# Two layers of a hybrid attention backbone: transposed head pairs, two-tile scores, normalised probabilities and stationary values in the attention stage

## The chip, the cores and the metric

The kernel runs on one core of a Trainium2 chip. The metric is the device time of one execution, in microseconds (us); the time before is the median of three runs. One execution was also recorded by the hardware profiler, and all rows below come from it. PE is the matrix engine, DVE the vector engine, ACT the scalar engine, POOL the GpSimd engine, SP the engine whose queue starts most DMAs.

## The reference, cut to what matters

Two groups of 128 tokens (a prompt, t = 0, and a sample, t = 1) go through two layers. In each layer a projection gives queries, keys and values of three families of heads: A (6 query heads on 2 key/value heads, with a sink, that is, one more logit per head that takes part in the softmax but has no value), B (4 heads, for the sample with a bias of its position) and C (6 latent heads: query width 64 + 32, keys and values made from a latent of 128 columns, the 32 rotary columns shared by the heads). Prompt tokens see the 128 prompt tokens; sample tokens see the 128 sample tokens and 128 cached ones.

```
def dense_attention(q, k, v, scale, sink=None):
    ...
        s = jnp.einsum('bqhd,bkhd->bhqk', qi, k, preferred_element_type=jnp.float32) * scale
        ...
            p = softmax_f32(jnp.concatenate([s, s_sink], axis=-1))[..., :-1]
        return jnp.einsum('bhqk,bkhd->bqhd', p.astype(v.dtype), v)
...
    kv = (ckv_n @ p['c_w_ukv']).reshape(B, N, C_HEADS, C_NOPE + C_V)
    k_nope, v = kv[..., :C_NOPE], kv[..., C_NOPE:]
...
    x = x + g1 * (o @ p['w_out'])
```

Behind it stands, in each layer, a mixture of 64 experts with a router. All data are float32.

## The kernel before, in words

Every engine has its own program, written out by hand, and engines wait for one another by counting semaphores (S["prob"], S["p_t"] and so on). The order of each engine's instructions is the order of the code; nothing is reordered. Per layer: input projection (L722), latent transposes (L738, L744), latent projections (L757, L765), head transposes (L787), the attention groups (L842 to L880), output projection (L910), router, twenty expert steps and more.

**Weights.** A ring of four slots holds the weights; SP's program starts each load as soon as the slot's earlier content has been used. In order: input weights, parts of the modulation weights (w_ada), output weights, then the first 12 expert chunks of 1 MB (L479 to L491). The first six of these come when the last modulation parts have been used, the other six when the output projection has ended; between them, when all weighted values are done, the shared expert's weights go into the buffer of the queries (L486).

**Modulation.** The layer's later modulation is computed in parts (ada_part, L676) put between the attention groups at the indices in ada_at (L276): in layer 0 behind groups 2, 4, 5 and 7, 8, 9, in layer 1 behind 4, 6, 8. A part has two or three k of four matmuls each, which use four strips of 32 columns of the array. When the three parts of a third are done, DVE copies the result (ada_copy), PE transposes it (ada_turn, L687), DVE adds the bias (ada_add).

**Latents.** Queries of C are 8 multiplications of 288 columns (L757). Keys and values of C are 6 of 384 columns with tokens in the partitions (L765); DVE copies them apart, the keys into kc (L1453), the values into vc (L1454), the shared rotary columns six times per tile into kc (L1456).

**Head transposes.** The scores need queries and keys with the head dimension in the partitions. head_set (L774) transposes four heads into one bank of PSUM, 13 times: nine sets of keys (three tiles of 128 keys, 12 heads), four of the prompt's queries. DVE and ACT take turns to copy them out (copy_heads, L399). The sample's four sets come later (below).

**Groups.** There are twelve groups (L354): four of four heads for the prompt (one key tile), eight of two heads for the sample (two key tiles), so that each fills 512 columns. For group n, PE computes the scores (scores, L796) into bank n % 2; DVE adds the bias (L1473), takes the maximum (L1474) and the smaller of it and the sink (L1475); ACT takes the exponentials, with their sums, into pr (L1205); PE transposes the four 128x128 tiles of pr (probs_by_key, L811); ACT copies them into pt (key_copy, L1213); PE multiplies them with the values (weighted_values, L817): pt is stationary, 64 value columns move, and the result has the query tokens in the partitions. In PE's loop (L844) the transposes of group n are followed by the scores of group n + 2 and the values of group n - 1. The probabilities are not normalised here.

**Between the token groups.** At n = 3 PE finishes the prompt's values, computes the row of the shift (shift_row, L832), transposes the sample's queries (L859 to L866), and only then starts the scores of groups 4 and 5. DVE's finish (L1478) adds the sinks' exponentials to the sums, takes the reciprocal and scales the result into wide (L1487).

**Tail.** After group 11 DVE does the same for the sample, PE transposes the output of both token groups (L882 to L886), DVE and ACT copy it into ht (L1511, L1233), and the output projection starts.

## Time and profile before

| what | value |
|---|---|
| median of 3 runs | 1440.59 us |
| lowest and highest run | 1434.4, 1447.52 us |
| the profiled execution, its own time | 1435.69 us |
| its span, first to last instruction | 1433.9 us |
| PE busy | 1251.2 us, 87% |
| DVE busy | 299.1 us, 21% |
| ACT busy | 183.4 us, 13% |
| DMA, mean over the span | 345 GB/s |

The profiled execution has a time of its own, 1.8 us more than its span. Busy shares are means over stages that are bound by different things: in the expert stages the DMA moves about 420 GB/s in most slices of the page, in the attention stages less. A matmul in float32 shows as two records, a transpose as one. The granted clock of PE (PEclk) is given as a share of 2.4 GHz; 0.50 is 1.2 GHz. In a timeline row stand the start, the length of the merged records, the engine, the line, the operation, and in brackets how long the engine had been idle and what ended that.

### The profile page before, as it was taken

The numbers are of one execution on the slowest core, as the hardware profiler recorded it, in microseconds if no ns is written. First come the engines' busy times: TensorE is split into PE (matmuls) and PEld (weight loads), VectorE is DVE, ScalarE is ACT, GpSimd is POOL, SyncE is SP. The second block draws the span as 40 slices with busy tenths as digits, with TensorE's granted clock in tenths as the row PEclk, the third lists the DMA queues.
The fourth block names the chain that finished last, engine by engine and source line by source line (L and its number), as shares of the span: only waits on it lengthen the run. The fifth ranks groups of instructions, "written<-read, shape, count | busy, mean of one in ns | idle before, by whom it ended". The sixth has DMA issues, their size and how long they took to land.

```text
span 1433.9 us, 22869 instructions
## 1 busy us (share of the span) xinstructions
PE 1251.2 (87%) x9590; PEld 844.3 (59%) x9590; DVE 299.1 (21%) x834; ACT 183.4 (13%) x444; POOL 58.0 (4%) x95
## 2 busy tenths in 40 slices
PE   5898997988998998987789889798899899898774
PEld 3346586655574765655444668665558566665543
DVE  0125224121310110110021522412131111111003
ACT  1003311100010110100010331111001011011001
POOL 2210005000000000000000000100000000000000
PEclk9899998999998999998989999899999999999986
DMA  9587747899998999999946753689999899999990
GB/s 358 199 330 310 270 189 285 333 422 422 409 393 356 420 421 421 420 421 420 421 186 244 304 199 124 260 319 422 421 401 393 367 421 420 420 421 421 421 380 30
DMA packets 75019, 494.47 MB, mean 345 GB/s; under 512 B 8532, under 2 KB 12904, under 8 KB 19368
## 3 DMA queue, kind: packets, MB, share of 16 engines
q1 hardware_dynamic: 71480, 484.26, 82.9%
q0 software_dynamic: 3440, 8.77, 1.9%
q8 instruction: 76, 1.25, 0.4%
q14 instruction: 23, 0.19, 0.0%
HBM read 490.69 MB, written 2.50 MB: 344 GB/s over the span
## 4 chain that ended last, share of the span: by engine, by line
PE 41%; issue 35%; DMA 15%; DVE 5%; POOL 1%; SPq 1%; ACT 1%; DVEq 0%; ACTq 0%; POOLq 0%
DMA ring<-in_exp_w_down 9%; PE ps L722 7%; PE ps L1048 7%; PE ps L1076 5%; DMA ring<-in_exp_w_up 4%; PE ps L910 4%; PE ps L1011 4%; PE ps L1095 3%; PE ps L683 3%; DMA ring<-in_w_ada 2%; PE ps L807 1%; PE ps L827 1%; PE ps L964 1%; PE ps L814 1%; PE ps L787 1%
## 5 line engine op out<-in xcount | busy, mean ns | idle before, releaser
L1048 PE MATMUL ps<-ring,kt_buf 128*32 128x256 f32 (+2 forms) x4096 | 334.4, 418 | 79.7 <-DMA ring<-in_exp_w_up 71.9
L1048 PEld LDWEIGHTS ps<-ring,kt_buf 128*32 128x32 f32 (+2 forms) x4096 | 203.7, 128 | 204.9 <-issue 127.3
L1011 PE MATMUL ps<-kt_buf,z 128*128 128x128 f32 x1408 | 179.9, 282 | 1.4 <-DVE kt_buf L1589 1.4
L1011 PEld LDWEIGHTS ps<-kt_buf,z 128*128 128x128 f32 x1408 | 169.4, 196 | 15.8 <-issue 14.4
L1076 PE MATMUL ps<-ring,kt_buf 128*32 128x512 f32 (+1 forms) x1024 | 159.5, 616 | 18.1 <-DMA ring<-in_exp_w_down 18.1
L1095 PE MATMUL ps<-kt_buf 128*128 128x256 f32 x672 | 155.9, 385 | 0.0
L1095 PEld LDWEIGHTS ps<-kt_buf 128*128 128x128 f32 x672 | 124.5, 190 | 48.6 <-issue 19.1
L722 PE MATMUL ps<-ring,ht 128*128 128x456 f32 x256 | 101.5, 560 | 3.9 <-DVE ht L1325 3.9
L1076 PEld LDWEIGHTS ps<-ring,kt_buf 128*32 128x32 f32 (+1 forms) x1024 | 45.2, 121 | 93.3 <-issue 90.0
L1695 DVE SCALAR_TENSOR_TENSOR kt_buf<-kt_buf,ps 128x256 f32<-128x256 f32 x42 | 17.7, 421 | 322.4 <-ACT kt_buf L1256 322.4
L722 PEld LDWEIGHTS ps<-ring,ht 128*128 128x128 f32 x256 | 49.8, 195 | 55.5 <-issue 50.2
L1262 ACT ACTIVATE kt_buf<-ps 128x512 f32<-128x512 f32 x42 | 25.1, 597 | 339.8 <-PE ps L1063 339.8
L1700 DVE TENSOR_TENSOR kt_buf<-kt_buf,ps 128x256 f32<-128x256 f32 x42 | 17.7, 421 | 218.1 <-PE ps L1048 211.6
L910 PE MATMUL ps<-ht,ring 128*128 128x256 f32 x256 | 58.4, 382 | 2.8 <-DVE ht L1511 2.8
L1709 DVE COPY kt_buf<-ps 128x512 f32<-128x512 f32 x42 | 29.0, 691 | 152.0 <-PE ps L1076 152.0
L683 PE MATMUL ps<-ring,csilu 128*32 128x512 f32 x384 | 51.6, 677 | 4.8 <-DMA ring<-in_w_ada 3.7
L910 PEld LDWEIGHTS ps<-ht,ring 128*128 128x128 f32 x256 | 47.6, 190 | 9.3 <-DVE ht L1511 3.4
L1256 ACT ACTIVATE kt_buf<-ps 128x256 f32<-128x256 f32 x42 | 16.1, 383 | 268.6 <-PE ps L1048 268.6
L1624 DVE COPY kt_buf<-ps 128x512 f32<-128x512 f32 x44 | 30.4, 691 | 84.9 <-PE ps L1011 84.9
L1266 ACT ACTIVATE kt_buf<-ps 128x512 f32<-128x512 f32 x42 | 25.1, 597 | 157.0 <-PE ps L1076 157.0
L1249 ACT ACTIVATE kt_buf<-ps 128x512 f32<-128x512 f32 x44 | 26.3, 597 | 92.0 <-PE ps L1011 92.0
L1205 ACT ACTIVATE heads<-ps,nmax 128x128 f32<-128x128 f32 (+1 forms) x64 | 26.1, 424 | 53.0 <-DVE nmax L1475 53.0
(277 smaller groups left out, 856.5 us busy)
## 6 DMA issues: line engine op xcount, KB each, us to landing
ring<-in_exp_w_gate SPq DMA_DIRECT2D x128, 1024.0 KB, 16.9
ring<-in_exp_w_up SPq DMA_DIRECT2D x128, 1024.0 KB, 19.1
ring<-in_exp_w_down SPq DMA_DIRECT2D x128, 1024.0 KB, 19.3
ring<-in_w_ada SPq DMA_DIRECT2D x12, 3072.0 KB, 13.0
ring<-in_w_ada SPq DMA_DIRECT2D x6, 2048.0 KB, 14.1
ring<-in_w_in SPq DMA_DIRECT2D x6, 1824.0 KB, 15.5
ring<-in_w_out SPq DMA_DIRECT2D x4, 2048.0 KB, 9.1
ring<-in_w_in SPq DMA_DIRECT2D x4, 912.0 KB, 7.3
```

Of the source, the lines that this page charges most:

```text
L683: last = pe.matmul(ps[32 * q:32 * q + 32, 7, :], csilu[:, k, :], ring[:, slots[l][ent], o:o + 512], start=(k == 0), stop=(k == KD - 1))
L722: last = pe.matmul(ps[:, 4 * t + n, 0:NZ], ht[:, k, t * T:(t + 1) * T], ring[:, slots[l][("in", i)], o:o + NZ], start=(k == 0), stop=(k == ...
L910: last = pe.matmul(ps[:, 4 + c % 4, (c // 4) * 256:(c // 4) * 256 + 256], w, ht[:, k, :], start=(k == 0), stop=(k == KD - 1))
L1011: last = pe.matmul(ps[:, 4 + b, (c % 4) * P:(c % 4 + 1) * P], h2[:, t, c * P:(c + 1) * P], pick[:, t, :], start=(t == 0), stop=(t == NG - 1))
L1048: last = pe.matmul(ps[w * e:w * (e + 1), b, 0:DE], xg[:, k, w * e:w * (e + 1)], half_of(chunk_of(l, load_of(part, i, e)))[:, k, :], start= ...
L1076: last = pe.matmul(ps[w * e:w * (e + 1), 4 + b, :], sa[:, 256 + k * P + w * e:256 + k * P + w * (e + 1)], down_of(chunk_of(l, load_of("dow ...
L1095: last = pe.matmul(xview[:, c, :], ysb[:, c * P:(c + 1) * P], sa[:, 0:NG * T], start=(i == 0 and c % 2 == 0), stop=True, skip_group_check= ...
L1205: last = act.activation(pr[:, n % 2, j * w:(j + 1) * w], ps[:, n % 2, j * w:(j + 1) * w], ACT.Exp, bias=nmax[:, h0 + j:h0 + j + 1], accum_ ...
L1249: act.activation(xg[:, 4:8, :].rearrange("p a b -> p (a b)"), ps[:, 5, :], ACT.Copy)\
L1262: act.activation(sa[:], ps[:, 7, :], ACT.Copy).then_inc(S["sa"], 1)
L1624: dve.tensor_copy(xg[:, 0:4, :].rearrange("p a b -> p (a b)"), ps[:, 4, :]).then_inc(S["xga"], 1)
L1709: dve.tensor_copy(ysb[:, 0:512], ps[:, 4, :]).then_inc(S["ya"], 1)
```

## The change

- **Order of heads.** TURN lists the 16 heads in pairs of an even and an odd one; groups run over places in this list. The last eight places of the sample's groups come in the order 8, 12, 10, 14.
- **Pairs.** The input projection's query columns of A are stored so that one slice of 128 columns holds two heads (move_z copies them in two pieces). A pair is transposed at once into 128 partitions; ten sets (one of the rotary keys, three of keys, three of A and B queries, three of C queries) take the place of 13 + 4, all ahead of the groups.
- **Latent keys** are made transposed: 6 multiplications with 64 weight columns each and 384 moving ones; ACT copies them. The values are 3 multiplications. The rotary columns are transposed once per tile and copied for the six heads by DVE.
- **Scores** of a sample head over both key tiles are one multiplication of 256 columns.
- **Normalising** is done on the probabilities, per group, by DVE, ahead of their transposes; the sinks' exponentials belong to each group.
- **Values** are stationary (64 columns), the transposed probabilities move (128 columns); the result comes out transposed, even heads in partitions 0 to 63, odd ones in 64 to 127, and is copied into ht half by half. The transposes of the output, wide and finish go.
- ada_add comes one group later; the sums of PE's, ACT's and DVE's waits follow.

```diff
+PAIRS = A_GROUP + B_H // 2
+QSLOTS, KSLOTS = PAIRS + C_H, 1 + B_H // 2 + C_H
+TURN = (0, 1, 2, 11, 3, 4, 5, 10, 6, 13, 8, 15, 7, 12, 9, 14)
 ...
-        score_groups = [(0, h, 4) for h in range(0, NH, 4)] + [(1, h, 2) for h in range(0, NH, 2)]
+        score_groups = [(0, i, 4) for i in range(0, NH, 4)] + [(1, i, 2) for i in (0, 2, 4, 6, 8, 12, 10, 14)]
         NSG = len(score_groups)
 
-        def key_head(h):
-            return h // A_GROUP if h < A_H else h - A_H + A_KV
+        def has_sink(n):
+            t, h0, nh = score_groups[n]
+            return any(h < A_H for h in TURN[h0:h0 + nh])
 ...
+        head_sets = [("kr", 0)] + [("k", i) for i in range(KEYT)] + [("q", a) for a in range(0, PAIRS, 2)] + \
+            [("c", h) for h in range(0, C_H, 2)]
+        NHS = len(head_sets)
+        QK_D, QK_A = (NHS + 1) // 2, NHS // 2
 ...
+            if kind == "kr":
+                dst = kt[CN:CD, :, 1 + B_H // 2:, :]
+                src = ps[CN:CD, bank, 0:KEYT * T].rearrange("p (i n) -> p i n", i=KEYT).unsqueeze(2)\
+                    .to_broadcast([CR, KEYT, C_H, T])
 ...
+                by_head = w_ukv[:].rearrange("p (h s d) -> p h s d", s=2, d=HD)
                 for i in range(KEYT):
-                    b = 2 * i
-                    if i:
-                        pe.wait_ge(S["qkv_c"], 5 * l + i)
-                    for n in range(2):
-                        last = pe.matmul(ps[:, b + n, 0:384], ckvt[:, i, :], w_ukv[:, n * 384:(n + 1) * 384],
-                                         start=True, stop=True)
-                    last.then_inc(S["qkv_mm"], 1)
+                    pe.matmul(ps[:, (0, 1, 6)[i], 0:C_H * HD].rearrange("p (h d) -> p h d", d=HD), ckvt[:, i, :],
+                              by_head[:, :, 1, :], start=True, stop=True).then_inc(S["v_mm"], 1)
+                for c in range(C_H):
+                    if c in (0, 2):
+                        pe.wait_ge(S["qc_c"], 2 * l + c // 2 + 1)
+                    if c >= 4:
+                        pe.wait_ge(S["v_c"], 3 * l + c - 3)
+                    pe.matmul(ps[0:CN, (c + 2) % 6, 0:KEYT * T], by_head[:, c, 0, :],
+                              ckvt[:].rearrange("p i n -> p (i n)"), start=True, stop=True).then_inc(S["kn_mm"], 1)
 ...
+                        at, q, k = place_of(TURN[h0 + j])
+                        w = len(tiles) * T
+                        last = pe.matmul(ps[:, b, j * w:(j + 1) * w].rearrange("p (i n) -> p i n", n=T), qt[at, q, t, :],
+                                         kt[at, tiles[0]:tiles[-1] + 1, k, :], start=True, stop=True)
 ...
-                    pe.wait_ge(S["prob"], NSG * l + n + 1)
+                    pe.wait_ge(S["norm"], NSG * l + n + 1)
 ...
-                        pe.wait_ge(S["o"], 2 * l + 1)
-                    for j in range(nh):
-                        h = h0 + j
-                        for m, i in enumerate(tiles):
+                        pe.wait_ge(S["ot_d"], 2 * l + 1)
+                    if n == 5:
+                        pe.wait_ge(S["ot_a"], 2 * l + 1)
+                    for m, i in enumerate(tiles):
+                        for j in range(nh):
+                            h = TURN[h0 + j]
                             o = (j * len(tiles) + m) * T
-                            last = pe.matmul(ps[:, 4 + h // 8, (h % 8) * HD:(h % 8 + 1) * HD],
-                                             pt[:, n % 2, o:o + T], value_of(h, i),
+                            last = pe.matmul(ps[HD * (h % 2):HD * (h % 2 + 1), 4 + h // 8, h // 2 % 4 * T:(h // 2 % 4 + 1) * T],
+                                             value_of(h, i), pt[:, n % 2, o:o + T],
                                              start=(m == 0), stop=(m == len(tiles) - 1))
 ...
                     probs_by_key(n)
-                    if n + 2 < 4:
+                    if n + 2 < NSG:
                         scores(n + 2)
-                    if n >= 1 and n != 4:
-                        weighted_values(n - 1)
                     if n == 3:
-                        weighted_values(3)
                         pe.wait_ge(S["ada_add"], ada_first[l] + 1)
                         shift_row()
-                        for m in range(4):
-                            kind, i, h0 = q_sets[1][m]
-                            if m == 3:
-                                pe.wait_ge(S["qk_d"], QK_D * l + QK_D0 + 1)
-                            for j in range(4):
-                                last = pe.transpose(ps[0:dim_of(h0 + j), Q1_BANK[m], j * T:(j + 1) * T],
-                                                    query_of(h0 + j, i), ident)
-                            last.then_inc(S["qk_t"], 1)
-                        pe.wait_ge(S["qk_d"], QK_D * (l + 1))
-                        pe.wait_ge(S["qk_a"], QK_A * (l + 1))
-                        scores(4)
-                        scores(5)
-                    if n >= 4 and n + 2 < NSG:
-                        scores(n + 2)
+                    if n >= 1:
+                        weighted_values(n - 1)
 ...
-                for t in range(NG):
-                    pe.wait_ge(S["o"], 2 * l + t + 1)
-                    for c in range(KD):
-                        last = pe.transpose(xview[:, c, t * T:(t + 1) * T], wide[:, t, c * P:(c + 1) * P], ident)
-                last.then_inc(S["o_t"], 1)
-                pe.wait_ge(S["ot_c"], 2 * l + 2)
+                pe.wait_ge(S["ot_d"], 2 * l + 2)
 ...
+                        if (c, k) == (0, 4):
+                            pe.wait_ge(S["ot_a"], 2 * l + 2)
 ...
                 for n in range(NSG):
                     if n == 4:
-                        key_copy(3)
-                        act.wait_ge(S["esum"], 2 * l + 1)
-                        act.activation(esink[:], esink[:], ACT.Exp).then_inc(S["esink"], 1)
                         act.wait_ge(S["row_t"], l + 1)
-                        act.activation(row16, ps[0:16, 3, 0:P], ACT.Copy)
-                        act.activation(row1, ps[0:1, 3, P:2 * P], ACT.Copy).then_inc(S["row_c"], 1)
-                        for m in range(1, 4, 2):
-                            act.wait_ge(S["qk_t"], QK_T * l + NKQ + m + 1)
-                            copy_heads(act, sets, NKQ + m, Q1_BANK[m], True)
+                        act.activation(row16, ps[0:16, 6, 0:P], ACT.Copy)
+                        act.activation(row1, ps[0:1, 6, P:2 * P], ACT.Copy).then_inc(S["row_c"], 1)
                     probs(n)
-                    if n >= 1 and n != 4:
+                    if n >= 1:
                         key_copy(n - 1)
+                    if n == 5:
+                        act.wait_ge(S["pv"], NSG * l + 4)
+                        act.activation(ht[:, 4:8, 0:T], ps[:, 5, :].rearrange("p (c n) -> p c n", n=T), ACT.Copy)\
+                            .then_inc(S["ot_a"], 1)
                 key_copy(NSG - 1)
-                act.wait_ge(S["esum"], 2 * l + 2)
-                act.activation(esink[:], esink[:], ACT.Exp).then_inc(S["esink"], 1)
-                act.wait_ge(S["o_t"], l + 1)
-                act.activation(ht[:, 4:8, :], xview[:, 4:8, :], ACT.Copy).then_inc(S["ot_c"], 1)
+                act.wait_ge(S["pv"], NSG * (l + 1))
+                act.activation(ht[:, 4:8, T:2 * T], ps[:, 5, :].rearrange("p (c n) -> p c n", n=T), ACT.Copy)\
+                    .then_inc(S["ot_a"], 1)
 ...
+                    if n == 0:
+                        dve.tensor_copy(z[:, t, 0:O_KA].rearrange("p (a j d) -> p a j d", j=A_KV, d=HD),
+                                        ps[:, 4 * t, 0:O_KA].rearrange("p (j a d) -> p a j d", j=A_KV, d=HD))
+                    lo = O_KA if n == 0 else n * NZ
+                    dve.tensor_copy(z[:, t, lo:(n + 1) * NZ], ps[:, 4 * t + n, lo - n * NZ:NZ]).then_inc(S["z_d"], 1)
 ...
+                    for j in range(nh):
+                        h = TURN[h0 + j]
+                        if t == 1 and A_H <= h < A_H + B_H:
+                            then(dve.tensor_tensor(b[:, j, 0:T], b[:, j, 0:T], bias_b[:, h - A_H, :], ALU.add))
+                    at = slice(h0, h0 + nh)
+                    if not has_sink(n):
+                        dve.tensor_reduce(nmax[:, at], b, AX.X, ALU.max, negate=True).then_inc(S["nmax"], 1)
+                        return
+                    then(dve.tensor_reduce(nmax[:, at], b, AX.X, ALU.max, negate=True))
+                    then(dve.tensor_tensor(nmax[:, at], nmax[:, at], nsink[:, at], ALU.min))
+                    dve.tensor_tensor(esink[:, at], sink[:, at], nmax[:, at], ALU.add).then_inc(S["nmax"], 1)
 ...
+                def normalise(n):
+                    t, h0, nh = score_groups[n]
+                    at = slice(h0, h0 + nh)
+                    dve.wait_ge(S["prob"], NSG * l + n + 1)
+                    if has_sink(n):
+                        then(dve.tensor_tensor(sums[:, at], sums[:, at], esink[:, at], ALU.add))
+                    then(dve.reciprocal(rden[:, at], sums[:, at]))
+                    p = pr[:, n % 2, :].rearrange("p (h w) -> p h w", h=nh)
+                    dve.tensor_tensor(p, p, rden[:, at].unsqueeze(2).to_broadcast([P, nh, 512 // nh]), ALU.mult)\
+                        .then_inc(S["norm"], 1)
+                def values_out(t):
+                    dve.wait_ge(S["pv"], NSG * l + (4 if t == 0 else 10))
+                    dve.tensor_copy(ht[:, 0:4, t * T:(t + 1) * T], ps[:, 4, :].rearrange("p (c n) -> p c n", n=T))\
+                        .then_inc(S["ot_d"], 1)
 ...
                 for n in range(NSG):
-                    if n == 4:
-                        finish(0)
-                        for m in range(0, 4, 2):
-                            dve.wait_ge(S["qk_t"], QK_T * l + NKQ + m + 1)
-                            copy_heads(dve, sets, NKQ + m, Q1_BANK[m], False)
                     maxima(n)
+                    if n:
+                        normalise(n - 1)
+                    if n == 5:
+                        values_out(0)
                     if n == 5:
                         dve.wait_ge(S["shr_mm"], l + 1)
                         dve.tensor_copy(shr[:], ps[:, 6, 0:NG * E]).then_inc(S["shr"], 1)
                     for i, at in enumerate(ada_at[l]):
                         if n == at[-1] + 1:
                             ada_copy(ada_first[l] + 1 + i)
-                        if n == at[-1] + 2:
+                        if n == at[-1] + 3:
 ...
+                normalise(NSG - 1)
+                values_out(1)
+                for i, at in enumerate(ada_at[l]):
+                    if at[-1] + 3 >= NSG:
+                        ada_add(ada_first[l] + 1 + i)
```

## Rows read from the trace of the kernel before

**Rows 1.** Waits of SP's DMA queue, 60 to 260 us: us in total, times, longest.

```profile
SPq L455 <- PE ps L683: 53.6, 5, 22.2
...
SPq L474 <- PE ps L910: 32.5, 1, 32.5
```

**Rows 2.** Windows: start:end, length, busy us (instructions) by engine, PEclk, DMA, GB/s.

```profile
113.80:120.40 6.60, 5.85 (x52) 5.59 (x52) 5.38 (x9) 3.71 (x9) 0.00 (x0) 1.00 1.02 423
121.02:186.91 65.89, 59.17 (x444) 43.11 (x443) 19.13 (x45) 22.97 (x83) 1.08 (x2) 0.87 0.71 279
182.10:185.40 3.30, 3.30 (x17) 2.95 (x15) 1.22 (x1) 0.00 (x0) 0.00 (x0) 0.50 1.02 430
185.60:186.90 1.30, 0.00 (x0) 0.00 (x0) 1.26 (x2) 0.99 (x1) 0.00 (x0) 1.00 1.00 422
186.90:221.00 34.10, 34.09 (x184) 30.65 (x184) 8.44 (x32) 3.06 (x8) 0.00 (x0) 1.00 0.29 103
810.72:867.25 56.53, 48.60 (x377) 37.87 (x376) 18.54 (x43) 22.97 (x83) 1.07 (x2) 0.91 0.53 210
...
831.00:838.50 7.50, 7.44 (x37) 3.42 (x37) 0.00 (x0) 1.52 (x6) 0.00 (x0) 0.57 0.00 0
```

**Rows 3.** Timeline of PE, layer 1: S(0), T(0), T(3), T(4), T(11), the output projection.

```profile
810.72 2.05 PE L807 MATMUL ps<-kt_buf,heads 64*128 64x128 f32 x16
814.39 0.66 PE L814 MATMUL ps<-tbl,heads 128*128 128x128 f32 x4 [1.63 <-ACT heads L1205]
...
820.73 0.66 PE L814 MATMUL ps<-tbl,heads 128*128 128x128 f32 x4 [0.29 <-ACT heads L1205]
...
831.06 1.11 PE L814 MATMUL ps<-tbl,heads 128*128 128x128 f32 x4 [1.14 <-ACT heads L1205]
...
859.98 0.66 PE L814 MATMUL ps<-tbl,heads 128*128 128x128 f32 x4 [2.13 <-ACT heads L1205]
...
867.25 5.02 PE L910 MATMUL ps<-ht,ring 128*128 128x256 f32 x22 [1.39 <-DVE ht L1511]
```

**Rows 4.** The same of layer 0: S(0), T(0), T(4), T(11), the output projection.

```profile
121.02 2.05 PE L807 MATMUL ps<-kt_buf,heads 64*128 64x128 f32 x16
124.69 1.12 PE L814 MATMUL ps<-tbl,heads 128*128 128x128 f32 x4 [1.63 <-ACT heads L1205]
...
145.93 0.66 PE L814 MATMUL ps<-tbl,heads 128*128 128x128 f32 x4 [1.14 <-ACT heads L1205]
...
177.69 0.65 PE L814 MATMUL ps<-tbl,heads 128*128 128x128 f32 x4 [1.23 <-ACT heads L1205]
...
186.91 3.29 PE L910 MATMUL ps<-ht,ring 128*128 128x256 f32 x14 [1.39 <-DVE ht L1511]
```

**Rows 5.** Timeline of PE, layer 1: shift_row, a modulation part, S(8), a modulation part.

```profile
823.25 1.95 PE L838 MATMUL ps<-w_router,modl 128*1 128x64 f32 x32
...
834.11 4.45 PE L683 MATMUL ps<-ring,csilu 128*32 128x512 f32 x24
...
842.84 1.16 PE L807 MATMUL ps<-kt_buf,heads 64*128 64x128 f32 x8
843.92 2.78 PE L683 MATMUL ps<-ring,csilu 128*32 128x512 f32 x24
```

**Rows 6.** Timeline of DVE: an SBUF operation of 512 columns, the maximum of group 8, a reciprocal.

```profile
97.80 0.68 DVE L1414 TENSOR_TENSOR bias_b<-bias_b,tbl 128x512 f32<-128x512 f32 x1
...
844.03 0.43 DVE L1473 TENSOR_TENSOR ps<-ps,bias_b 128x256 f32<-128x256 f32 x1 [1.16 <-PE ps L807]
844.50 0.69 DVE L1474 TENSOR_REDUCE nmax<-ps 128x2 f32<-128x512 f32 x1
...
861.62 0.25 DVE L1485 RECIPROCAL rden<-sums 128x16 f32<-128x16 f32 x1
```

**Rows 7.** Timeline of ACT, layer 1: a copy of the shift's row, an exponential of the sample.

```profile
825.24 0.27 ACT L1221 ACTIVATE rdiag<-ps 16x128 f32<-16x128 f32 x1 [3.12 <-PE ps L838]
...
842.91 0.47 ACT L1205 ACTIVATE heads<-ps,nmax 128x256 f32<-128x256 f32 x1 [1.28 <-DVE nmax L1475]
```

218 lines of the change are left out of this document (101 added, 117 removed).

## The prediction, made before the change was run

> **What bounds the kernel now.** I read the page first: the two expert stages, which are most of the span, move about 420 GB/s and wait for weights; the change does not touch them. It touches the attention stage of each layer, between the latent projections and the output projection. So the question is whether time saved there survives. In the waits of the DMA queue, the expert loads of layer 0 wait 32.5 us for the output projection (L910), and the loads of the modulation weights 53.6 us for their matmuls (L683) [rows 1]. The reader is to see that in both the DMA waits for PE, not PE for the DMA; during the output projection the DMA engines are busy for 0.29 of the time [rows 2]. A microsecond won or lost in attention therefore moves everything behind it and counts fully; I found no load that would come late if attention were up to 10 us shorter.
>
> Then the timeline of PE, cut at a few marks [rows 3, 4]. I call T(n) the four transposes of the probabilities of group n (L814), S(n) its scores (L807), W(n) its weighted values (L827), and "turn" the time from one T to the next. From the first S to the first L910 it took 56.53 us in layer 1 and 65.89 in layer 0. In layer 1: S(0) to T(0) 3.67, T(0) to T(3) 6.34, T(3) to T(4) 10.33, T(4) to T(11) 28.92, T(11) to L910 7.27. In layer 0: 3.67, T(0) to T(4) 21.24, T(4) to T(11) 31.76, then 9.22. Two stretches are bubbles by construction: T(3) to T(4), in which the sample's queries are transposed between the token groups, and the tail, in which the output is scaled, transposed and copied.
>
> Last, the granted clock: 0.87 and 0.91 over the two stages, 0.57 in 831.0 to 838.5 [rows 2], that is, mostly 1.2 GHz; there a modulation part (12 multiplications, L683) takes 4.45 us that takes 2.78 at 2.4 GHz [rows 5]. What went before: PE had waited 1.14 us before T(4) [rows 3]. Of the six waits over 1 us ahead of a T in the two layers (1.63, 1.14, 1.23 and 1.63, 1.14, 2.13 [rows 3, 4]), five were followed by such a fall; only the 1.63 us before T(0) of layer 1 was not.
>
> **The change part by part.** *Removed for good.* The bubble T(3) to T(4): no queries are transposed there any more. But ACT now copies the rows of the shift before the exponentials of group 4, and that waits for PE's shift_row, behind S(5). So: T 0.45 (52 transposes took 5.85 us [rows 2]; four of them), S 1.0, shift_row 2.15 (L838's 1.95 [rows 5] and one transpose), the two copies 0.5 (L1221 took 0.27 [rows 7]), two exponentials with their sums 1.1 (0.47 each, the sum apart [rows 7]), the sinks' one 0.2, then the normalising, 1.1: 6.45 us where 10.3 stood. The tail: L885, L1487, the sums of the sinks, L1511 and L1233 go. Left are T(11), ACT's copy of 0.6 and W(11), 1.75 in layer 1; in layer 0 W(10), the transposes of a modulation part and W(11), 2.0. The first half's copies run before; the last one (0.6) lies beside the first four matmuls of L910.
>
> *The front.* The value projection is 3 multiplications of 384 columns instead of 6, but 6 more make the latent keys: PE gets to the transposes about 1.3 us later, and has 34 of them instead of 52 (2.0 us less). DVE makes 3 copies for 15. But it now copies the rotary keys once for six heads, 2304 elements per partition; a pass over 512 takes 0.69 [rows 6], so some 2.5 to 3.1 us, taken as 2.5, and three more copies of DVE queue behind it. Walked through, S(0) comes 0.4 us earlier (between 1 earlier and 1 later). The copy of z in two pieces costs 0.1, included.
>
> At this place the Trainium skill (TensorE: Matmul & The Clock Gate, Part 4: PE-mode transpose) says that transposes do not count as busy for the clock. The rows differ: 52 of them ran at 1.00, and behind L885's, at 0.50, the clock was back before any other matmul [rows 2]. By the rule the 34 would run at half clock, 3.8 us more in each layer; the measurement decides, and I leave it out.
>
> *Scores and values.* S streams the same columns (2 of 256 for 4 of 128): 1.08 us from S to the next instruction [rows 5], at least 0.9 by its columns, taken as 1.0; DVE starts 1.19 after S does, 842.84 to 844.03 [rows 5, 6]. W streams 128 columns instead of 64, but the heads of a pair use different columns of the array: 0.45 if a pair runs together (four strips do in L683), 0.85 if not.
>
> *Added: the normalising, and its place.* For each group DVE forms a reciprocal (0.25 for 16 columns, taken 0.2) and multiplies 128x512 in SBUF; the like form took 0.68 at L1414 [rows 6]; 0.6 is its pitch and so the least. That is 0.9 us, 1.1 with the sinks' sum. Its place counts more: T(n) waits for normalise(n), which DVE issues after maxima(n+1), which waits for S(n+1), which PE issues after T(n-1). So a turn is one serial chain: T 0.45, S to DVE 1.19, maximum 0.72, normalising 0.9, hop 0.05: 3.3 us. Sinks add 0.35 to the maximum and 0.2 to the normalising, the bias of one head 0.3 (256 columns took 0.43 [rows 6]). Before, T waited for the exponentials alone, and a turn without modulation took about 2.5. PE works 1.9 of the 3.3 us; 1.4 it waits. With a modulation part (2.75, or two thirds of it, 1.9) PE is the longer: 0.45 + 1.0 + 0.45 + 2.75 = 4.65.
>
> *Queued behind a waiting DVE.* At n = 5 DVE waits for the shift's product (0.5 us on PE, after the part at n = 4) and has shr, maxima(6) and normalise(5) to do before T(5): 0.25 + 1.07 + 1.1 + 0.1 = 2.5 us in which PE waits. Each ada_copy does the same, 0.65 and a maximum and a normalising: 2.6 to 2.9 us, twice in layer 0, once in layer 1. Before, these stood off the path, as T did not wait for DVE.
>
> *Sum at full clock.* Layer 1: S(0) to T(0) 5.2 (1.19, the maximum 1.1, four exponentials 1.4 and the sinks' 0.3, the normalising 1.1, hops); T(0) to T(3) 3.5 + 3.3 + 3.65 = 10.45; T(3) to T(4) 6.45; T(4) to T(11) 7.65 (4.65 + 0.5 + 2.5) + 3.85 (both sinks) + 4.65 + 3.6 (bias) + 6.45 (3.8 + 2.65) + 3.6 + 2.75 (two transposing sets, W, DVE's addition, the normalising) = 32.55; tail 1.75: 56.4 against 56.53. Layer 0, its parts at other groups: 5.2; 3.5 + 3.3 + 4.65 = 11.45; 6.45; 7.65 + 6.7 + 3.8 + 5.25 + 4.65 + 6.45 + 1.0 = 35.5; 2.0: 60.6 against 65.89. With the front: 5.3 + 0.1 + 0.8 = 6.2 us less.
>
> *The clock.* But 65.89 and 56.53 hold the falls of now, and the new waits are more and longer: 5 to 6 per layer of 2.4 us or more, or of 1.4 in a row, against 3. At half clock T and S double, so a chained turn grows by 1.4; a turn bound by PE that begins so grows by 1.7, as L683's did (4.45 less 2.78). Chained turns open to it: 3 in layer 0, 6 in layer 1; others that follow a wait: 5 in each, the tail among them. That is 9 x 1.4 + 10 x 1.7 = 29.6 us if every wait brings a fall; as five of six did, 24.7. Bounds: 0 and 29.6.
>
> 24.7 - 6.2 = 18.5 us slower. The profiled execution took 1435.69 (span 1433.9, 1.8 around it); the median of the runs is 1440.59, and they spread from 1434.4 to 1447.52. So 1454.2 by the one, 1459.1 by the other; I take the middle, 1457.
>
> **Rivals.** *The clock falls no more than now.* 0.87 of 65.89 and 0.91 of 56.53 mean 17.1 and 10.2 us at half clock, which cost about half, 13.6 in all; with the same in the new kernel it is 13.6 - 6.2 = 7.4 slower, 1446. For it: neighbouring waits share a fall, and the modulation parts bring the clock back (the one at 843.92 ran at full clock [rows 5]). Against it: T(0) to T(3), where in layer 1 nothing is long enough to bring it back.
>
> *Not slower: the clock holds.* Place: the waits of 1.4 us in each chained turn and of 2.5 behind ada_copy. If they are too short to cost the 2.4 GHz, as the 1.63 us before T(0) of layer 1 was [rows 3], the price of 24.7 is gone: 6.2 us faster, 1434. It is decided at T(1) to T(3) of layer 1: at 1.00 there, this one holds. Against it: the 1.14 us before T(4). The Trainium skill (TensorE: Matmul & The Clock Gate, Why this matters for your kernels) warns of long gaps between bursts of matmuls, not of short ones; by that rule this rival would win, and the trace speaks against it.
>
> *The pairs do not run together.* Then W stays at 0.85, and 0.4 us come back in some 13 turns and tails bound by PE: 5 us on top, 1462. Against it: L683's strips.
>
> *My chain is wrong*, and a turn stays at 2.5: then the two bubbles are won whole, about 18 us, 1422. Nothing in the code as I read it allows that.
>
> **How the numbers follow.** Forecast 0.55, clock as now 0.20, clock holds 0.12, pairs 0.06, chain wrong 0.07. About 1% (14.4 us) is what a measurement of this kernel tells from no change. The forecast's case lies mostly above +14.4 (0.44 of its 0.55), the pairs wholly; clock as now and clock holds are within 1%; only the last is faster by more. So slower 0.50, same 0.43, faster 0.07. The range goes from the clock that holds, 1434, to every wait with its fall on the highest run, 1447.5 + 23.4 = 1471; the forecast's own is 1446 to 1471.
>
> **What would show it.** Right: DVE's normalising named as what ends PE's wait before nearly every T; turns without modulation of 3.3 us or more; waits of 2.4 us or more before T(5) and behind each ada_copy; a granted clock under 0.8 from T(0) to T(3); no L885, and L910 within 3 us of T(11) in both layers; W under 0.5 us at full clock. Wrong: turns of 2.5, a clock near 1.00 in the loop, or L910 of layer 1 less than 60 us after its S(0).

## The result, and the profile after

The changed kernel took 1473.38 us (median of four runs, 1468.72 to 1477.68), the kernel before, beside it on the same chip, 1437.49 (four runs, 1431.52 to 1447.52): a ratio of 1.0242, 95% interval 1.0168 to 1.0315. It is slower, as forecast, but by 16 us more than the forecast's 1457 allows for, and 2.4 us above the end of its range (1471). The profiled execution took 1468.72 us with a span of 1466.9, 33.0 us longer than the span of before.

Line numbers have moved. S (the scores) is L834, T (the transposes of the probabilities) L841, W (the weighted values) L856, a modulation part L697, the row of the shift L867, the output projection L919; on DVE the maximum is L1489 or L1491, the multiplication of the normalising L1504 (L1503 and L1512 in some of the versions below). The probabilities show under the name kt_buf. First the attention stage of each layer, S(0) to the first L919, and T(0) to T(3), in the windows of the changed kernel (columns as in [rows 2]):

```profile
122.98:202.97 79.99, 64.18 (x379) 33.69 (x379) 25.14 (x66) 22.44 (x85) 1.08 (x2) 0.74 0.53 205
826.57:899.86 73.29, 55.50 (x312) 32.05 (x312) 24.16 (x64) 22.44 (x85) 1.07 (x2) 0.71 0.36 140
128.24:147.99 19.75, 17.42 (x73) 9.66 (x73) 4.89 (x12) 5.10 (x22) 0.00 (x0) 0.53 0.08 31
831.82:848.33 16.51, 13.23 (x49) 8.74 (x49) 4.89 (x12) 5.11 (x22) 0.00 (x0) 0.50 0.01 3
```

The stages were 65.89 and 56.53 us [rows 2]: 14.1 and 16.8 longer now, 30.9 of the 33.0. PE is busy for only 5.0 and 6.9 us more; its granted clock fell from 0.87 and 0.91 to 0.74 and 0.71. From T(0) to T(3) PE ran at 1.2 GHz nearly throughout. The other 2.1 us: the first S comes 1.96 later in layer 0, of which 1.8 is there before the latent transposes start; the rest of the kernel is as it was within 0.4. The eleven profiles of this study that have the same instructions up to there show that S at 121.56 to 124.27, so 1.8 us is within what the start varies by.

The timeline of PE in layer 1, the rows that answer to [rows 3]:

```profile
826.57 2.60 PE L834 MATMUL ps<-kt_buf,heads 64*128 64x128 f32 x16 [0.34 <-ACT heads L424]
831.82 1.11 PE L841 MATMUL ps<-tbl,kt_buf 128*128 128x128 f32 x4 [2.66 <-DVE kt_buf L1504]
832.87 2.96 PE L834 MATMUL ps<-kt_buf,heads 64*128 64x128 f32 x8
837.62 1.12 PE L841 MATMUL ps<-tbl,kt_buf 128*128 128x128 f32 x4 [1.79 <-DVE kt_buf L1504]
838.66 2.96 PE L834 MATMUL ps<-kt_buf,heads 64*128 64x128 f32 x8
843.22 1.11 PE L841 MATMUL ps<-tbl,kt_buf 128*128 128x128 f32 x4 [0.54 <-DVE kt_buf L1504]
...
848.33 1.11 PE L841 MATMUL ps<-tbl,kt_buf 128*128 128x128 f32 x4 [0.94 <-DVE kt_buf L1504]
...
857.18 0.66 PE L841 MATMUL ps<-tbl,kt_buf 128*128 128x128 f32 x4 [2.04 <-DVE kt_buf L1504]
...
864.98 0.66 PE L841 MATMUL ps<-tbl,kt_buf 128*128 128x128 f32 x4 [2.37 <-DVE kt_buf L1504]
...
896.91 1.11 PE L841 MATMUL ps<-tbl,kt_buf 128*128 128x128 f32 x4 [1.08 <-DVE kt_buf L1504]
...
899.86 5.46 PE L919 MATMUL ps<-ht,ring 128*128 128x256 f32 x21
```

Where ACT's exponentials stood in the brackets, DVE's normalising now stands. S of four heads has a record of 2.96 us; T takes 1.11 where it takes 0.66 at full clock. In the page's groups the waits sum up to 33.6 us over both layers:

```profile
L841 PE MATMUL ps<-tbl,kt_buf 128*128 128x128 f32 x96 | 22.1, 371 | 33.6 <-DVE kt_buf L1504 33.6
```

### The profile page after: what moved, and what is told of

It is laid out like the page before. It is cut to its first block, busy times and chain, and to the rows that moved or that the text cites. A ratio compares the mean times of both kernels' runs of the same rounds, so it can differ in the third digit from the quotient of the medians.

```text
span 1466.9 us, 22587 instructions
## 1 busy us (share of the span) xinstructions
PE 1261.4 (86%) x9438; PEld 824.6 (56%) x9438; DVE 306.2 (21%) x852; ACT 187.5 (13%) x454; POOL 58.4 (4%) x95
## 4 chain that ended last, share of the span: by engine, by line
PE 42%; issue 34%; DMA 15%; DVE 6%; POOL 1%; SPq 1%; ACT 1%; DVEq 0%; ACTq 0%; POOLq 0%
DMA ring<-in_exp_w_down 9%; PE ps L736 7%; PE ps L1057 7%; PE ps L1085 5%; DMA ring<-in_exp_w_up 4%; PE ps L919 4%; PE ps L1020 3%; PE ps L697 3%; PE ps L1104 3%; PE ps L834 3%; DMA ring<-in_w_ada 2%; PE ps L841 1%; PE ps L973 1%; DVE kt_buf L1504 1%; PE ps L856 1%
## 5 line engine op out<-in xcount | busy, mean ns | idle before, releaser
L1057 PE MATMUL ps<-ring,kt_buf 128*32 128x256 f32 (+2 forms) x4096 | 330.9, 414 | 81.5 <-DMA ring<-in_exp_w_up 73.6
L1274 ACT ACTIVATE kt_buf<-ps 128x512 f32<-128x512 f32 x42 | 25.1, 597 | 339.7 <-PE ps L1072 339.7
L697 PE MATMUL ps<-ring,csilu 128*32 128x512 f32 x384 | 54.0, 704 | 6.6 <-DMA ring<-in_w_ada 5.3
L919 PE MATMUL ps<-ht,ring 128*128 128x256 f32 x256 | 59.1, 385 | 0.0
L919 PEld LDWEIGHTS ps<-ht,ring 128*128 128x128 f32 x256 | 48.1, 192 | 6.5 <-issue 0.5
L841 PE MATMUL ps<-tbl,kt_buf 128*128 128x128 f32 x96 | 22.1, 371 | 33.6 <-DVE kt_buf L1504 33.6
L1278 ACT ACTIVATE kt_buf<-ps 128x512 f32<-128x512 f32 x42 | 25.1, 597 | 158.1 <-PE ps L1085 158.1
L834 PE MATMUL ps<-kt_buf,heads 64*128 64x128 f32 (+3 forms) x128 | 43.7, 463 | 0.7 <-ACT heads L424 0.7
## 6 DMA issues: line engine op xcount, KB each, us to landing
ring<-in_exp_w_gate SPq DMA_DIRECT2D x128, 1024.0 KB, 16.8
```

The source lines that it names most:

```text
L697: last = pe.matmul(ps[32 * q:32 * q + 32, 7, :], csilu[:, k, :], ring[:, slots[l][ent], o:o + 512], start=(k == 0), stop=(k == KD - 1))
L834: last = pe.matmul(ps[:, b, j * w:(j + 1) * w].rearrange("p (i n) -> p i n", n=T), qt[at, q, t, :], kt[at, tiles[0]:tiles[-1] + 1, k, :], ...
L841: last = pe.transpose(ps[:, 2 + n % 2, j * T:(j + 1) * T], pr[:, n % 2, j * T:(j + 1) * T], ident)
L919: last = pe.matmul(ps[:, 4 + c % 4, (c // 4) * 256:(c // 4) * 256 + 256], w, ht[:, k, :], start=(k == 0), stop=(k == KD - 1))
L1057: last = pe.matmul(ps[w * e:w * (e + 1), b, 0:DE], xg[:, k, w * e:w * (e + 1)], half_of(chunk_of(l, load_of(part, i, e)))[:, k, :], start= ...
L1274: act.activation(sa[:], ps[:, 7, :], ACT.Copy).then_inc(S["sa"], 1)
```

## The experiments

The theory at this point: T(n) waits for a chain (T(n-1), S(n+1), DVE's maximum, DVE's normalising), its waits bring the clock down, and at half clock the chain is longer again. There are two rivals: that the waits are the price of the normalising itself, wherever it stands; or that the low clock alone is the loss. "T(0) to T(3)" below is layer 0 / layer 1, each stage from its S(0) to the output projection, and the clock that of T(0) to T(3).

| version | run, us | stage, layer 0 | stage, layer 1 | T(0) to T(3) | clock |
|---|---|---|---|---|---|
| before | 1435.69 | 65.89 | 56.53 | 10.94 / 6.34 | 0.71 / 1.00 |
| changed | 1468.72 | 79.99 | 73.29 | 19.75 / 16.51 | 0.53 / 0.50 |
| scores first | 1434.45 | 65.42 | 57.94 | 15.68 / 12.06 | 0.56 / 0.50 |
| normalising first | 1447.99 | 68.50 | 61.57 | 17.19 / 12.86 | 0.53 / 0.50 |
| DVE's copies later | 1451.10 | 64.33 | 70.84 | 19.69 / 16.51 | 0.53 / 0.50 |
| waits filled | 1461.48 | 73.08 | 73.48 | 14.03 / 11.73 | 1.00 / 1.00 |
| equal heights together | 1477.66 | 80.81 | 80.12 | 17.81 / 15.33 | 0.55 / 0.50 |
| shift's row early | 1465.94 | 76.18 | 71.19 | 18.48 / 14.82 | 0.63 / 0.58 |
| three shifts | 1424.30 | 54.80 | 50.15 | 14.28 / 12.05 | 0.62 / 0.50 |
| and equal heights | 1418.05 | 53.57 | 47.86 | 13.63 / 11.46 | 0.62 / 0.50 |
| and the shift's row early | 1404.70 | 46.78 | 39.44 | 9.23 / 6.52 | 1.00 / 1.00 |

Each time is that of the execution whose profile is read; medians and ratios stand with the runs that were repeated. In the kernel before, T(0) to T(3) holds no scores of the sample. The versions ran on three chips. The kernel before took 1442.91 us (one run) beside "scores first", "DVE's copies later", "waits filled" and the version without the normalising; its median of seven runs was 1442.10 beside the two with the shift's row early, and 1440.71 beside the other four.

**Scores first.** PE issues S(n+2) ahead of T(n), so that nothing of the normalising stands before it.

```diff
-                    probs_by_key(n)
                     if n + 2 < NSG:
                         scores(n + 2)
+                    probs_by_key(n)
```

> Edit: PE issues the scores of group n + 2 before the transposes of group n, so that the next maximum no longer waits for normalise(n). Nothing is left out; all work is the same. Theory (a serial chain, made dearer by the half clock that its waits bring): turns without modulation fall to 2.2 to 2.6 us, the clock from T(0) to T(3) is over 0.9, the stages from the first scores to the output projection fall from 80.0 to about 64 in layer 0 and from 73.3 to about 55 in layer 1; in all about 34 us less, near 1440. Rival (the normalising is simply more work for DVE, wherever it stands): no change beyond 7 us, near 1469.

1434.45 us, from a single run: two lines of PE's program exchanged give back the loss, as no difference to the 1442.91 of the kernel before can be told. Windows of the two stages and of T(0) to T(3), layer 1:

```profile
122.67:188.09 65.42, 57.76 (x379) 31.87 (x379) 25.07 (x66) 22.12 (x85) 1.08 (x2) 0.82 0.64 248
809.43:867.37 57.94, 51.41 (x311) 31.48 (x312) 23.99 (x64) 21.89 (x85) 1.07 (x2) 0.76 0.43 169
816.31:828.37 12.06, 12.06 (x46) 7.96 (x46) 4.89 (x12) 4.58 (x19) 0.00 (x0) 0.50 0.00 0
```

DVE does the same work (4.89 us from T(0) to T(3) in both kernels), yet PE no longer waits in that stretch: 12.06 us busy of 12.06. So the normalising costs PE no wait there once the next scores are already on their way. That decides against the first rival. The clock is still at its lower level, where the expectation had it over 0.9: the 4.45 us that layer 1 gained from T(0) to T(3) came at the same 0.50, so the low clock alone is not the loss either.

**Normalising first.** The other link of the chain: DVE issues the normalising of group n - 1 ahead of the maximum of group n; PE's order is that of the changed kernel.

```diff
-                    maxima(n)
                     if n:
                         normalise(n - 1)
+                    maxima(n)
```

> DVE's program issues normalise(n-1) ahead of maxima(n) instead of behind it; PE's order stays that of the changed kernel (T(n), then S(n+2)). Theory (the loss is the serial chain, and either of its two links can open it): the wait of T(n) for S(n+1) is gone. What is left of a turn is the maximum 0.7 to 1.05, the exponentials 1.0 to 1.4, the normalising 0.9, some 3.2 us on DVE and ACT, beside which PE works; T(0) to T(3) of layer 1 falls from 16.51 to 12 to 13 us (PE's own work at half clock), as it did with PE's order turned round (12.06), and the run takes about 1443 us (1436 to 1450). Rival (only the place of the scores in PE's queue matters, DVE's order doesn't): 16.5 us stay and the run takes 1462 or more.

1447.99 us, and T(0) to T(3) of layer 1 went from 16.51 to 12.86, all of it busy:

```profile
822.17:835.03 12.86, 12.86 (x48) 8.75 (x49) 5.91 (x15) 6.08 (x28) 0.00 (x0) 0.50 0.01 4
```

Opening either link frees the chain. PE's order is worth more: with DVE's alone, PE still waits 2.04 us before T(4) in both layers, where with the scores first it waits 0.9, ahead of S(6).

**DVE's copies later.** The copy of the shift's product at n = 6, each copy and addition of a third of the modulation one group later.

```diff
-                    if n == 5:
+                    if n == 6:
                         dve.wait_ge(S["shr_mm"], l + 1)
...
-                        if n == at[-1] + 1:
+                        if n == at[-1] + 2:
                             ada_copy(ada_first[l] + 1 + i)
-                        if n == at[-1] + 3:
+                        if n == at[-1] + 4:
...
```

> Edit: DVE takes the shift's copy and each ada_copy one group later, and ada_add with them, so that no normalising is queued behind a wait for PE's modulation; PE's order stays as in the change. Theory (five waits of 2.4 to 2.9 us, each with its fall of the clock): the waits before T(5) and behind ada_copy shrink to those of an ordinary turn (about 1.4), and the stages lose 5 to 9 us in layer 0 and 3 to 6 in layer 1: 1454 to 1461. Rival (the chain sets each turn, and what is queued in it hardly counts): under 4 us in all, 1465 or more.

1451.1 us, more than expected of it. The waits of 2.4 us before T(5) and of 2.5 to 2.8 behind the copies are gone, but the layers differ: 15.7 us less in layer 0, 2.5 in layer 1. In layer 0 the clock, back at 1.00 behind the part before T(3), stayed there to the end of the stage, although waits of 2.04 us before T(4) and 1.52 before T(7) were left. In layer 1 it was low when T(4) came, and with waits of 1.3 to 1.6 us before T(6), T(8) and T(10) the stage had a clock of 0.69. So not every wait of this length is followed by a fall:

```profile
123.40:187.73 64.33, 55.32 (x379) 29.70 (x380) 25.15 (x66) 22.44 (x85) 1.08 (x2) 0.84 0.60 233
811.88:882.72 70.84, 58.53 (x312) 33.14 (x312) 24.54 (x64) 22.44 (x85) 1.07 (x2) 0.69 0.37 144
```

**Waits filled.** Multiplications of a constant tile, whose results nobody reads, stand in PE's waits: three behind S(1), then two, one and one.

```diff
...
+                pe.wait_ge(S["ada_add"], ada_first[l] + 1)
+                busy(3)
...
+                    if n < 3:
+                        busy((2, 1, 1)[n])
```

> Edit: PE multiplies constants into an unused bank while it would wait: three multiplications of 512 columns behind S(1), then two, one and one in the turns of groups 0, 1 and 2. Extra work, no result is changed. Theory (the half clock doubles T and S in these turns): with PE kept at work the granted clock from T(0) to T(3) is 0.95 or more instead of 0.59 and 0.61, and T(0) to T(3) falls from 16.5 to 11 to 12 us in layer 1 and from 19.8 to 12 to 13 in layer 0; about 12 us less in all. Rival (the waits of the chain are the loss and the clock only follows): T(0) to T(3) within 1.5 us of 16.5 and 19.8, or longer by the extra work.

The clock held, 1.00 in T(0) to T(3) of both layers, and the stretch fell by 5.7 and 4.8 us:

```profile
127.69:141.72 14.03, 13.96 (x81) 6.99 (x81) 4.89 (x12) 5.10 (x22) 0.00 (x0) 1.00 0.11 46
824.61:836.34 11.73, 11.31 (x56) 6.31 (x56) 4.89 (x12) 5.09 (x22) 0.00 (x0) 1.00 0.01 2
```

So the clock there is brought down by the waits. (The 0.59 and 0.61 of the expectation belong to longer windows, from S(0) on; for T(0) to T(3) they were 0.53 and 0.50.) Layer 0's 14.03 us is above the 12 to 13 expected, and the run was 7 us shorter than the changed kernel's profiled one, not 12. The stage of layer 1 gained nothing, though: the waits of 2.04 and 2.37 us before T(4) and T(5) were as before, and from T(4) on the clock was low for longer than in the changed kernel. A gain in one stretch can be lost in the next.

**Without the normalising.** PE transposes the exponentials as they are, and T waits for them. The normalising is left out, so the routing behind the attention sees other values, the expert stage differs, and the total says nothing; layer 0's stage can be compared.

```diff
-                    pe.wait_ge(S["norm"], NSG * l + n + 1)
+                    pe.wait_ge(S["prob"], NSG * l + n + 1)
...
-                normalise(NSG - 1)
```

> Edit: the normalising of the probabilities is left out (no reciprocal, no multiplication, no sum with the sinks), and the transposes wait for the exponentials, as before the change. Theory (normalising in the chain is the whole loss): turns without modulation of about 2.2 us, bound by PE, a clock over 0.9, stages of about 57 and 48 us instead of 80.0 and 73.3, near 1421: below the kernel before, whose stages took 65.9 and 56.5. Rival (part of the loss lies in the scores, the value pairs or the latent keys): stages no shorter than 65.9 and 56.5, 1440 or more.

61.27 us instead of 57 in layer 0, at a clock of 0.84 instead of over 0.9: PE does not wait from T(0) to T(3), but runs there at half clock from the wait before T(0) on.

```profile
123.26:184.53 61.27, 56.68 (x379) 30.37 (x379) 14.58 (x36) 21.48 (x85) 1.09 (x2) 0.84 0.67 262
127.39:145.04 17.65, 17.65 (x73) 9.73 (x73) 2.40 (x5) 5.92 (x28) 0.00 (x0) 0.52 0.17 71
```

It is only 4.2 us shorter than the stage of "scores first", which normalises everything, in another order. So leaving the normalising out wins little more than moving the scores ahead of it: its place was dear, not its work.

**Equal heights together.** S(2) and S(3) hold heads of 64 and of 96 rows in turns; only their order is changed.

```diff
-                    for j in range(nh):
+                    for j in ((0, 2, 1, 3) if t == 0 and h0 >= 8 else range(nh)):
```

> Only the order of the four scores multiplications in the prompt's groups 2 and 3 is changed: the two heads of 64 rows first, then the two of 96, instead of in turns. Theory (each change between 64 and 96 rows on the array costs about 0.2 us at full clock, 0.25 to 0.3 at half): with one change left of three, the scores of these groups shrink from records of 2.96 us to about 2.4 at half clock (the kernel before, with one change in its group 2, took 2.37 at half), 0.5 us each, about 2 us in all: near 1470 on a chip on which the changed kernel takes 1472. Rival (the extra time comes from the half clock and the form of the keys alone): the records stay at 2.96. The total can't decide this; the records do.

The records decide, and they fell to 2.37, in both layers. S(2) of layer 0:

```profile
127.88 2.37 PE L834 MATMUL ps<-kt_buf,heads 64*128 64x128 f32 x8
```

The kernel before had shown the same price, in rows of its timeline that were not read for the forecast. Its S(2) has one change of height, its S(3) none; layer 0 at half clock, layer 1 at full:

```profile
125.74 2.37 PE L807 MATMUL ps<-kt_buf,heads 64*128 64x128 f32 x8
...
128.76 1.91 PE L807 MATMUL ps<-kt_buf,heads 96*128 96x128 f32 x8
...
814.98 1.35 PE L807 MATMUL ps<-kt_buf,heads 64*128 64x128 f32 x8
...
816.60 1.06 PE L807 MATMUL ps<-kt_buf,heads 96*128 96x128 f32 x8
```

Two changes fewer are 0.59 us at half clock (2.96 less 2.37), 0.3 each; at full clock 1.74 (below) less 1.35, 0.2 each. The changed kernel's sample groups show it once more: in layer 1, at half clock, S(4) has two heads of 64 rows and S(5) one of each height, and they differ by 0.30.

```profile
844.26 2.07 PE L834 MATMUL ps<-kt_buf,heads 64*128 64x256 f32 x4
...
849.37 2.37 PE L834 MATMUL ps<-kt_buf,heads 64*128 64x256 f32 x4
```

The Trainium skill (TensorEngine Tiling (Array Packing), Tiling Modes) says that changing the tiling mode, not just the tile, drains the engine; by its list a head of 64 rows fits a mode of two row tiles and one of 96 doesn't. The price of a change agrees with that; which mode the array was in, no run shows. T(0) to T(3) of layer 1 lost 1.18 us, as PE's S stands in the chain. The run itself was not shorter: 1477.66 us, at the upper end of the changed kernel's four, with the clock low for longer behind T(4). A single total of this kernel can't show 2 us.

**Shift's row early.** PE computes the row of the shift in the wait before T(0) instead of behind T(3).

```diff
                 scores(1)
+                pe.wait_ge(S["ada_add"], ada_first[l] + 1)
+                shift_row()
...
-                    if n == 3:
-                        pe.wait_ge(S["ada_add"], ada_first[l] + 1)
-                        shift_row()
```

> The same move of the shift's row alone, on the changed kernel: it fills 2.15 of the 2.66 us that PE waits before T(0). Theory (each wait of the chain brings the clock down by itself): S(2) runs at full clock (1.74 instead of 2.96), but the wait of 1.8 before T(1) is still there, and the clock falls there instead; T(0) to T(3) gains 1 to 3 us a layer, T(3) to T(4) 2.2 as the copies of the row no longer wait: 1473 falls to 1463 to 1468. Rival (the wait before T(0) alone sets the clock of the whole stretch): T(0) to T(3) at 1.00, 11 us in both layers: 1450 to 1455.

Timeline of PE, layer 0, from the row of the shift to S(3):

```profile
126.83 1.95 PE L867 MATMUL ps<-w_router,modl 128*1 128x64 f32 x32
129.46 0.66 PE L841 MATMUL ps<-tbl,kt_buf 128*128 128x128 f32 x4 [0.68 <-DVE kt_buf L1503]
130.04 1.74 PE L834 MATMUL ps<-kt_buf,heads 64*128 64x128 f32 x8
133.57 0.82 PE L841 MATMUL ps<-tbl,kt_buf 128*128 128x128 f32 x4 [1.79 <-DVE kt_buf L1503]
134.32 2.96 PE L834 MATMUL ps<-kt_buf,heads 64*128 64x128 f32 x8
```

With 0.68 us of wait left before T(0) the clock holds through S(2) (1.74 us, at 1.00), and falls behind the 1.79 before T(1) (S(3) 2.96 us, at 0.50): one turn later than before, as the theory had it. The run took 1465.94 us, within its 1463 to 1468. The rival, that the first wait sets the clock of the whole stretch, falls. Here the 1.79 us before T(1) cost the clock, and so did the 1.53 us before T(0) in the version without the normalising. The Trainium skill (TensorE: Matmul & The Clock Gate, Why this matters for your kernels) warns of long gaps only; the measurement decides.

**Three shifts, then equal heights, then the shift's row.** Scores first and DVE's copies later, both as above, and ACT's copies of the shift's row behind the exponentials of group 4:

```diff
                 for n in range(NSG):
+                    probs(n)
                     if n == 4:
                         act.wait_ge(S["row_t"], l + 1)
...
-                    probs(n)
                     if n >= 1:
```

> Three shifts of order at once: PE issues S(n+2) ahead of T(n); DVE does the shift's copy at n = 6, and each copy of a third of the modulation and its addition one group later; ACT copies the shift's rows behind the exponentials of group 4. Theory (the waits that were left with the scores turned round, 1.1 us before T(5), 1.6 before T(6) and 2.6 behind the copy of layer 0, 0.9 before S(6), go, and with them falls of the clock): 1427 us, 1422 to 1432, below the kernel before by about 1%. Rival (DVE's and ACT's work only moves, and T waits for it one group later): 1434 to 1438, like the scores turned round alone, no difference to the kernel before that can be told.

Median 1423.14 us (four runs), ratio to the kernel before 0.9846 (0.9782 to 0.9911). The waits that the expectation names are gone, as the theory had it. What each of the three shifts gave in this version was not taken apart. With the order of the heads besides:

> The three shifts of order of the run before, and the order of the scores in the prompt's groups 2 and 3 with the heads of equal height together. Theory: 0.4 to 0.55 us less for each of four groups, as T(0) to T(3) is bound by PE there: 1.5 to 2.2 us below the run before, 1425. Rival (heights cost nothing): equal to it within 1 us.

1417.48 us, ratio 0.982 (0.9758 to 0.9882). 5.7 us below the version without, and 6.2 by the profiled ones, where 1.5 to 2.2 were expected: S(2) and S(3) gave 1.2 from S(0) to the last T in layer 0, where the clock stayed low as long as before; layer 1 gained 2.3, as it came back to 1.00 within the row of the shift (2.45 us against 3.55). 2.7 us lie outside the attention stages, where nothing was changed. Of the waits that were left the longest is the 1.53 us between S(1) and S(2), and S(2) behind it ran at half clock, in layer 0:

```profile
128.15 2.37 PE L834 MATMUL ps<-kt_buf,heads 64*128 64x128 f32 x8 [1.53 <-ACT esink L1221]
```

The row of the shift was put there:

> On the version with all three shifts and the order of the scores, PE computes the row of the shift (one transpose and 16 multiplications, 2.15 us at full clock) behind S(1) instead of behind T(3), so in the wait of 1.53 us ahead of S(2) that is left. Theory (the fall of the clock at S(2) comes from that wait): the clock stays at 1.00 or comes back sooner between S(1) and T(3), the records of S(2) and S(3) fall from 2.37 towards 1.35, T(0) to T(3) of layer 1 from 11.46 to 7 to 8; with 2.15 to 2.5 us taken out behind T(3) and 0.6 put in ahead of S(2) that is 5 to 6 us in each layer: about 1406. Rival (the clock falls whatever fills the wait, as the multiplications of one row are no full load): the records stay at 2.37, only the shift's own time is won, 1.5 to 2 us a layer, 1414.

1404.33 us (four runs, 1403.59 to 1407.64), ratio to the kernel before 0.9753 (0.9724 to 0.9783). Windows of the two stages and of T(0) to T(3), then PE from the row of the shift to T(0), layer 0:

```profile
124.27:171.05 46.78, 46.18 (x379) 25.86 (x379) 25.14 (x66) 22.37 (x85) 1.09 (x2) 1.00 0.82 322
796.62:836.06 39.44, 38.29 (x311) 23.68 (x311) 24.45 (x64) 22.32 (x85) 1.07 (x2) 1.00 0.57 224
129.98:139.21 9.23, 9.15 (x70) 5.14 (x69) 4.98 (x12) 5.93 (x26) 0.52 (x1) 1.00 0.18 68
802.32:808.84 6.52, 6.45 (x46) 4.47 (x45) 4.99 (x12) 5.62 (x25) 0.00 (x0) 1.00 0.00 2
```

```profile
126.91 1.95 PE L867 MATMUL ps<-w_router,modl 128*1 128x64 f32 x32
128.79 1.35 PE L834 MATMUL ps<-kt_buf,heads 64*128 64x128 f32 x8
129.98 0.60 PE L841 MATMUL ps<-tbl,kt_buf 128*128 128x128 f32 x4
```

Both stages run at 1.00, and PE waits 0.6 and 1.15 us in them. The instructions are those of the changed kernel in another order; the stages are 33.2 and 33.9 us shorter than its own. So the change's loss was one of order, and of the clock that followed from the waits; it was not one of work. This version beats both kernels.

## Why the prediction was right in sign and too small

**What held.** The chain is as it was walked through. DVE's normalising is named before every T on which PE waited. S(0) to T(0) took 5.26 and 5.25 us (5.2 forecast), T(3) to T(4) 6.52 in layer 0 (6.45; 8.85 in layer 1, which began at half clock), the waits before T(5) 2.37 in both layers (2.5), those behind the modulation's copies 2.81, 2.54 and 2.54 (2.6 to 2.9). L885's transposes are gone, and the output projection follows T(11) by 3.04 and 2.95 us, at the mark of 3 (2.0 and 1.75 were forecast at full clock). The heads of a pair do run together: both start at 151.82. From the start of W to the next instruction it took 0.59 us at full clock (156.15 to 156.74), a little over the 0.5 named as the mark, and under the 0.85 of pairs run apart. The clock from T(0) to T(3) was 0.53 and 0.50, under the 0.8 named as the mark. The two rivals that trusted the clock fell at that mark; the rival that the chain is wrong fell with DVE's name in the brackets. Redone, the sums hold but for small things: the terms of T(3) to T(4) add up to 6.5, not 6.45, and the rivals' times count from two different values (1434 and 1422 from the median, 1446 and 1462 from the middle that gave 1457).

**What failed: the size of the term for the clock.** By the forecast's full-clock sums the stages are 60.6 and 56.4 us. They took 79.99 and 73.29: 36.3 us on top, where 24.7 was allowed. The turns show where the 11.6 is.

- *"A turn bound by PE that begins so grows by 1.7, as L683's did."* Only the growth of the modulation part was counted; T, S and W of that turn run at half clock too. Three such turns ran mostly at half clock (0.57, 0.58 and 0.54): T(2) to T(3) and T(7) to T(8) in layer 0, T(6) to T(7) in layer 1. They took 8.35, 9.33 and 9.01 us for 4.65, 5.25 and 4.65: 12.1 us on top, for 5.1 (4.3 with the five of six). The rows of the first:

```profile
139.64 1.11 PE L841 MATMUL ps<-tbl,kt_buf 128*128 128x128 f32 x4 [0.54 <-DVE kt_buf L1504]
140.69 2.07 PE L834 MATMUL ps<-kt_buf,heads 64*128 64x256 f32 x4
142.69 0.90 PE L856 MATMUL ps<-heads,z 128*64 128x128 f32 x5
...
143.74 4.32 PE L697 MATMUL ps<-ring,csilu 128*32 128x512 f32 x24
147.99 0.65 PE L841 MATMUL ps<-tbl,kt_buf 128*128 128x128 f32 x4
```

- *"S streams the same columns … taken as 1.0."* It streams them, but changes between 64 and 96 rows three times in S(2) and S(3). T(0) to T(1) and T(1) to T(2) took 5.80 and 5.60 us in both layers, for 3.5 and 3.3: 2.3 on top of each where the clock alone was to bring 1.4; the other 0.9 are three changes at 0.3. The turn behind them in layer 1, whose S(4) has two heads of one height, took 5.11 for 3.65, 1.46 on top, as forecast. Four turns: 9.2 us for 5.6 (4.7).
- All other turns and tails together: 14.9 us on top, where 15.7 was allowed. So the miss is in these two sizes: 12.1 and 9.2 for 4.3 and 4.7, that is 12.4, less 0.8. The count was about right: 15 of the 26 stretches between two marks lie 0.9 us or more above their sums, where five of six of the 19 open ones make 16. That rate came from six waits of the kernel before, so its fit is in part luck.

The remaining 2.9 us of the miss against the span are the front, which was to win 0.4 per layer and lost 0.15, and the 1.8 us at the start. In the front of layer 0 PE got to the transposes 1.3 us later and spent 1.9 less on them, as forecast, and DVE's copy of the rotary keys took 2.56 us for 2.5; but PE waited 1.42 us, 1.08 of it for that copy, where it had waited 0.78 between its transposes and S(0) before. No run took the front apart, so the cause stays open.

Of the range: its upper end was "every wait with its fall", but with the small sizes above, so it ended too low.

## What to carry to other kernels

Before a change puts a vector operation between two steps of the matrix engine, write down what its input waits for in the order that each queue issues; here PE no longer waited from T(0) to T(3) once the next scores were issued ahead of the transposes that wait for it. Price a lower clock over everything in a turn, not over its largest instruction. And look for independent matrix work to put into the first wait of a stage: 2.15 us of work that had to be done anyway, moved, took 13 us off the run, as the clock then stayed up.

## What the runs showed of the hardware

- A low clock can outlast the wait that caused it although PE is never idle again: with scores first, T(0) to T(3) of layer 1 took 12.06 us at 0.50, all busy, and the clock came back within the row of the shift behind it. With three shifts and equal heights the stretch took 11.46 us at 0.50; the same instructions, entered at 1.00, ran in 6.52 us at 1.00. Elsewhere it came back with neither that row nor a modulation part at work: in layer 0 of the kernel before, with 0.77 over W(1) and 1.00 right behind.
- What decides whether a wait of 1.5 to 2 us costs the clock was not settled. Behind 2.03 us before T(4) of layer 0 the changed kernel stayed at 2.4 GHz (T 0.65, the next part 2.78); behind 1.79 before T(1), with the shift's row early on the changed kernel, it fell.
- A change between stationary operands of 64 and of 96 rows cost about 0.2 us at 2.4 GHz and 0.3 at 1.2.
- The same edit moved the time by very different amounts in the two layers (15.7 and 2.5 us for DVE's later copies), and the changed kernel's own runs spread over 9 us. The last version's, with its stages at 1.00, spread over 4, but so do those of the version before it, whose clock falls (3.6): no run shows that the clock makes the spread.
